# Another PSUM bank for the matmul that spreads the decay sums, in a two-layer hybrid encoder

**Profiler page.** How to read it: one execution, slowest core, us unless ns; L and a number is a source line. 1 busy time by engine, 2 the same in 40 slices (tenths; PEclk the granted TensorE clock), 3 DMA queues, 4 the chain that set the end, 5 groups by cost and what they waited for, 6 DMA issues and landing times.

```text
span 4045.6 us, 62570 instructions; the slowest of 8 cores (4013.3 to 4045.6 us)
## 1 busy us (share of the span) xinstructions
PE 3439.2 (85%) x18172; PEld 1533.3 (38%) x18172; DVE 2264.4 (56%) x4005; ACT 1882.1 (47%) x3901; POOL 1791.5 (44%) x2215
## 2 busy tenths in 40 slices
PE   0648999998999899998999999988999768899677
PEld 0223344443434344443434343433434334343333
DVE  1135656565656566564656565655656438666375
ACT  0215545453636455553636464544546336455342
POOL 3134545444354445453553544454545334345332
PEclk9758999999999999999999999999999879999799
DMA  9894756467656755476656664585656255455365
GB/s 149 94 120 81 123 91 105 79 111 146 105 107 114 121 90 95 79 125 122 114 111 104 109 114 80 92 141 104 114 105 115 41 104 95 68 89 92 50 107 101
DMA packets 206943, 415.39 MB, mean 103 GB/s; under 512 B 33680, under 2 KB 86800, under 8 KB 206608
## 3 DMA queue, kind: packets, MB, share of 16 engines
q0 software_dynamic: 174560, 370.03, 57.3%
q1 hardware_dynamic: 32056, 41.37, 3.4%
HBM read 761.38 MB, written 20.84 MB: 193 GB/s over the span
## 4 chain that ended last, share of the span: by engine, by line
PE 64%; DMA 9%; DVE 9%; ACT 8%; issue 7%; POOL 2%; ACTq 0%; DVEq 0%; SPq 0%; POOLq 0%
PE pp L764 27%; PE pp L791 12%; PE pp L750 5%; DMA WU<-wada 4%; DMA WD<-wdn 4%; PE pp L513 3%; PE pp L534 3%; PE pp L525 2%; PE pp L712 2%; DVE SMP L1328 2%; PE pp L629 1%; PE pp L631 1%; PE pp L567 1%; DVE TMPF L1042 1%; DVE R L1249 1%
## 5 line engine op out<-in xcount | busy, mean ns | idle before, releaser
L764 PE MATMUL pp<-HTB,WU 128*128 128x512 bf16 x5632 | 1241.6, 380 | 3.6 <-DVE HTB L1036 3.6
L764 PEld LDWEIGHTS pp<-HTB,WU 128*128 128x128 bf16 x5632 | 549.2, 98 | 661.6 <-issue 7.7
L791 PE MATMUL pp<-ACTT,WD 128*128 128x512 bf16 x2816 | 680.0, 392 | 43.8 <-DMA WD<-wdn 39.9
L1301 DVE SCALAR_TENSOR_TENSOR R<-pp,VEC,R 128x511 f32<-128x511 f32 x480 | 358.4, 747 | 339.9 <-ACT FH L964 339.9
L960 ACT ACTIVATE R<-pp,VEC 128x512 f32<-128x512 f32 x480 | 373.5, 778 | 272.7 <-PE pp L764 257.3
L1545 POOL TENSOR_TENSOR ACTT<-R 128x512 bf16<-128x512 f32 x240 | 303.1, 1263 | 425.4 <-ACT R L985 341.2
L791 PEld LDWEIGHTS pp<-ACTT,WD 128*128 128x128 bf16 x2816 | 271.4, 100 | 391.8 <-issue 113.6
L1306 DVE SCALAR_TENSOR_TENSOR R<-pp,VEC,R 128x510 f32<-128x510 f32 x480 | 337.0, 744 | 25.3 <-DVE R L1301 0.5
L927 ACT ACTIVATE XBCh<-pp 128x512 f32<-128x512 f32 (+1 forms) x66 | 39.0, 591 | 525.6 <-PE pp L713 525.6
L1528 POOL TENSOR_TENSOR TMPF<-TMPF,SZ 128x512 f32<-128x512 f32 (+1 forms) x66 | 83.3, 1262 | 451.4 <-DVE TMPF L1226 451.4
L1350 DVE SCALAR_TENSOR_TENSOR XT<-pp,MOD,XT 128x512 f32<-128x512 f32 x128 | 96.0, 750 | 321.9 <-PE pp L791 321.7
(11 more groups left out here) (251 smaller groups left out, 5305.4 us busy)
## 6 DMA issues: line engine op xcount, KB each, us to landing
WU<-wup POOLq DMA_DIRECT2D x352, 512.0 KB, 5.9
WD<-wdn POOLq DMA_DIRECT2D x256, 352.0 KB, 6.4
WIN<-win POOLq DMA_DIRECT2D x64, 514.0 KB, 15.4
WU<-wout POOLq DMA_DIRECT2D x128, 256.0 KB, 7.8
WU<-wada POOLq DMA_DIRECT2D x48, 512.0 KB, 10.3
XT<-xT SPq DMA_DIRECT2D x64, 256.0 KB, 5.2
yT<-XT SPq DMA_DIRECT2D x64, 256.0 KB, 3.5
NG<-tv SPq DMA_DIRECT2D x8, 256.0 KB, 3.6
```

What stands on the lines that cost most here:

```text
L764: mm = e.matmul(BK[bank][:, :], lhsT=WU[f % 4][:, k, u * 128:(u + 1) * 128], rhs=HTB[:, k, t.c0:t.c0 + 512], start=k == 0, stop=k == 7)
L791: mm = e.matmul(BK[bank][:, :t.NT], lhsT=WD[n % NWD][:, fi, :], rhs=src[:, hf * 11 + fi, :], start=hf == 0 and fi == 0, stop=hf == 1 and f ...
L1301: e.scalar_tensor_tensor(out=acc[:, u, 1:512], in0=src[:, u, 0:511], scalar=VEC[:, l, col + 1:col + 2], in1=acc[:, u, 1:512], op0=ALU.mult ...
```

**Starting point.**

| what | value |
|---|---|
| time, median of 3 runs | 4052.58 us (4043.02 to 4518.91) |
| time of the profiled execution | 4047.54 us |
| its span, slowest core (core 7) | 4045.6 us; cores 4013.3 to 4045.6 us |
| TensorE matmul busy | 3439.2 us (85%), 18172 matmuls |
| VectorE, ScalarE, GpSimd busy | 2264.4, 1882.1, 1791.5 us |
| chain that ended last | TensorE 64%; DMA 9%; VectorE 9%; ScalarE 8%; issue 7% |
| granted clock, mean of the core | 0.940 |

**Reference program.**

```python
xbc, conv_new = causal_dwconv(xbc, conv_prev, conv_w, conv_b)      # width 4
xbc = jax.nn.silu(xbc)
dt = jax.nn.softplus(dt_raw + dt_bias)
a = -jnp.exp(a_log)
...
acs = jnp.cumsum(dtc * a, axis=2)
...
decay_end = jnp.exp(acs[:, :, -1:, :] - acs)
chunk_states = jnp.einsum('bcsh,bcshn,bcshp->bchpn', decay_end * dtc, bc, xc)
chunk_decay = jnp.exp(acs[:, :, -1, :])
...
up, ffn_new = causal_dwconv(h @ w_up, ffn_prev, conv_ffn_w, conv_ffn_b)   # width 3
u, gt = jnp.split(up, 2, axis=-1)
x = x + g2 * ((jax.nn.silu(gt) * u) @ w_down)
```

**Modification.** The constant `B_SEL`, the bank of the matmul `sel` and of its two readers, goes from 6 to 0. Bank 6 is one of the two banks of the convolution; bank 0 is used by the up- and the down-projection of the MLP. No instruction is added, removed or moved in its engine's list; the waits that `room` makes follow the new bank.

```diff
-        B_D, B_G, B_XT, B_YT, B_CH, B_DEN, B_YP, B_TRI, B_SEL = (4, 5), 7, 6, 7, 4, 5, 6, 7, 6
+        B_D, B_G, B_XT, B_YT, B_CH, B_DEN, B_YP, B_TRI, B_SEL = (4, 5), 7, 6, 7, 4, 5, 6, 7, 0
         B_N, B_MOD, B_UPS, B_DN = 3, 1, 7, (0, 1, 2)
```

**Outcome.** The edit cost 0.68% of the run time.

The change made the kernel slower by 0.68%: the ratio to the kernel before is 1.0068, with a 95% interval of 1.0038 to 1.0097. That is some 28 us: 4074 and 4075 us against 4043 to 4053 us before. All ratios and times given from here on leave out the executions in which the cores of a die ran at a lower clock than the others, which happens with either kernel.

A forecast was written before the change was run, and what follows sets the result against it. TensorE paces the stretch, but only because ScalarE holds it there. From 4052.6 us, 5 us gained and 30 us lost by the clock gave 4078 us, range 4046 to 4104.

The forecast's parts named there:

- The wait would go and come back further on: The spread's 55.2 us wait for the silu vanishes and moves behind two projections, 4 to 5 us ahead of the third convolution.
- Almost nothing would be gained: Third convolution still needs ScalarE's copy; nil gain in ten tiles, at most 1.2 us in the tile shown, 5 us in all.
- The clock would make it slower: Slow stretch falls over third convolution and up-projection: 2.2 to 3.1 us lost per tile, 35 to 50 in sixteen, taken as 30.
- The shared bank: No term in the prediction's sum; a rival in the later runs: sharing a bank with the MLP costs the time.
- sixteen tiles: The spread's wait counted once per main tile; gain of 5 us and clock loss of 35 to 50 us taken over sixteen.
- its cut to 30 us: Clock loss over third convolution and up-projection, 35 to 50 us, taken as 30 us because some windows would fall kindlier.
- the ten short waits: Third convolution already waited for ScalarE's copy in ten tiles before the change, so the gain there is nil.
- eight steps of the norm: ScalarE ends the copy for the third convolution at 1240.8, after the silu, the exponentials and these steps.
- back to back: ScalarE already worked without gaps ahead of the copy, so nothing in its queue before that copy starts earlier.
- The way out that the prediction named: Clock holds through the moved idle time or falls for a shorter stretch; slack and sample tiles' waits remain as gain: 4044 us.

**Why the prediction was right, and where it was off.**

The main cause of the measured outcome: moving the spread (the matmul that spreads the last decay sum over all partitions) to another bank saved no time, but moved 4 to 5 us of TensorE's idle time in 14 of the 15 tiles with an MLP from a place where the low clock behind it was hidden to the front of the third convolution and the first up-projection, where it is not. The first up-projection takes 8.4 us for it instead of 7.0 us.

**The wait would go and come back further on: right.** The prediction said that the wait of the spread for the silu of the first convolution (55.2 us) vanishes, and that TensorE then waits ahead of the third convolution for ScalarE's copy of the third projection, 4 to 5 us in each tile. The profile after the change has 71.6 us there in 18 waits, against 2.9 us before; the 14 waits in main tiles are 4.4 to 5.0 us each.

**Almost nothing would be gained: right.** The time from the silu's end to the start of the copy was 5.97 us before and 5.96 us after. So only the slack between copy and convolution was to be had. The prediction took 5 us over the run. The stretch from the cumulative sums to the first up-projection grew by 0.4 us a tile in the mean of eight cores, while the third convolution in it became 0.7 us slower; the 0.3 us between them is the gain, 4 us in 15 tiles. With the clock kept up by added matmuls the stretch was 0.2 us shorter than before, which gives 3 us.

**The clock would make it slower: right.** TensorE idle for 4 to 5 us was followed by a stretch at a low granted clock in both kernels: 0.50 over 6.2 us before, 0.60 over 6.7 us after. The change laid the slow stretch over the convolution and the first up-projection, behind which no later wait absorbed it. The first up-projection takes 8.43 us in the mean of 15 tiles and eight cores instead of 6.97 us, and with the convolution the loss is 2.2 us a tile, about 33 us, less the gain of 4 us. The run that shows it: with 16 matmuls added in the new wait of each main tile, the bank changed all the same, the clock in the convolution and the up-projection was 1.00, the first up-projection took 6.97 us, and the kernel came back to 0.9989 of the time before (interval 0.9976 to 1.0001). The counterpart: with 16 matmuls added in the old wait of the kernel before, the projections behind it ran at full clock as well, and the time stayed at 0.9996 (0.9976 to 1.0016). So the low clock was free in one place (within the 0.2% of that interval) and cost 0.7% in the other.

The Trainium skill, page "TensorE: Matmul & The Clock Gate", Part 1, describes a clock of two levels, 1.2 and 2.4 GHz, that follows how busy the array was just before, and adds that the number of slow matmuls differs from one run to the next. This case's trace agrees with the first: the stretch of 0.50 stands right behind 4.0 us of idle time. For the second it shows a spread from tile to tile within one execution: the 32 matmuls of the first up-projection took 6.9 us in every tile before the change, and between 7.4 and 9.1 us after it.

**The shared bank was no cause: right to leave it out.** With the spread in bank 2 instead of bank 0, both of which the MLP uses, the ratio was 1.0061 (1.0043 to 1.0079), the same as the change within its interval. With bank 0 kept and matmuls added in the wait, the loss was gone.

**Where a step was off.** The prediction counted sixteen tiles; the first main tile has no MLP beside it, so 15 pay. It put the loss by the clock at 35 to 50 us, from 4.5 to 6.2 us at half speed in each tile, and then took 30 us, on the ground that some tiles would be kinder. No row gave it the 4.5 us, and nothing measured the size of its cut to 30 us. Tiles do differ (7.4 to 9.1 us for the same 32 matmuls), and the measured loss is about 33 us (15 times 2.2 us), so the 30 us were close partly by luck. It took the ten short waits before the change as ten main tiles without slack; on that core seven of them are at the third convolution of a main tile, and three are in sample tiles. It counted eight steps of the norm ahead of ScalarE's copy; only four of ScalarE's stand between the silu and the copy (2.70 us), which changes nothing, as the copy's time was read from the trace. It called ScalarE's work ahead of the copy back to back; in the timeline ScalarE has gaps of 0.46 us and 1.05 us there, in which it waits for VectorE. They are the same before and after, so the sum didn't suffer. The prediction's sum, 25 us slower, stands against about 28 us measured.

**The way out that the prediction named did not come.** It said that the time would end at 4044 us, some 8 us under the old level, if the clock held through the moved idle time or fell for a shorter stretch. It didn't hold: on all eight cores every first up-projection of 32 matmuls was slower than before. Where it did hold, because matmuls were added in the wait, the time was 4046 to 4049 us, beside 4051 us for the kernel before.

**What to carry to other kernels.**

When a wait is taken away, follow the engine to the next thing that it needs from the engine that is really late, and count only the slack up to there; here it was 0.2 to 0.3 us of a wait of 3.5 us a tile. Then ask where TensorE's idle time will lie afterwards, because here the slow clock followed it: 4.0 us of idle time with another wait not far behind cost next to nothing, and 4.9 us in front of a long dense stretch of matmuls cost 2.2 us a tile. To test such a reading, fill the idle time with matmuls that change no result: if the time falls although work was added, and the granted clock behind it is back at 1.00, it was the clock.

**What the runs showed of the hardware.**

A remaining wait of 1.43 us behind the added matmuls, and one of 1.95 us in the other run with added matmuls, left the granted clock at 1.00; the waits of 4.9 us and, with the norm moved, of 1.2 and 3.5 us with 1.0 us of work between them were followed by a clock of 0.60 and 0.74 over the next 7 to 9 us. A kernel with the changed bank and 16 matmuls more in each of its main tiles came out about 0.1% from the kernel before, and some 0.8% faster than with the changed bank alone: added work of 3.5 us a tile paid for itself.
